# A feed-forward with two sums of weight blocks made out of place, its block products in another order, and its last round trips sent ahead of fetches

## The chip, the cores and the metric
The kernel runs on one core of one Trainium2 chip. Its time is the device time of one execution in microseconds (us); the number that counts is the median of several runs. The engines of a core are TensorE (PE, with its weight loads, PEld), VectorE (DVE), ScalarE (ACT), GpSimd (POOL) and SyncE (SP), which here does nothing but issue transfers (DMAs) to the core's 16 DMA engines.

## The reference
Activations are 256 x 1024 in float32. A first block has four layers, each x + 0.5 ffn1(x), x + mixer(x), x + 0.5 ffn2(x), with a gated delta rule, a stick-breaking or a sparse attention as the mixer; a second block of two layers with other mixers and a wider feed-forward follows. The change touches the eight feed-forwards of the first block:

```python
D_MODEL, D_FF = 1024, 2816
def swiglu(h, w_gu, w_down):
    gate, up = jnp.split(h @ w_gu, 2, axis=-1)
    return (jax.nn.silu(gate) * up) @ w_down
...
x = x + 0.5 * swiglu(rmsnorm(x, ffn1_norm[i]), ffn1_w_gu[i], ffn1_w_down[i])
...
x = x + 0.5 * swiglu(rmsnorm(x, ffn2_norm[i]), ffn2_w_gu[i], ffn2_w_down[i])
```

## The kernel before
**Weights.** All weights stream from HBM in pieces of 128 x 2048 numbers (1.05 MB, two DMAs of 512 KB, issued by SP in `sync_piece`, L3315) through a ring of five slots. A product in float32 is made of three matmuls: the weight is split into a high part (`hi`, ACT, L824) and a low part (`lo` = raw - hi, DVE, L862, written over `raw`), and PE multiplies hi, lo and hi with the high, the high and the low part of the activations (L476 to L478; L525 to L527 for block products). ACT and DVE split a piece three pieces ahead of PE (`AHEAD`); SP fills a slot again when PE has used the piece that was in it, five pieces back.

**A feed-forward's columns.** The gate and up weights are eleven columns of 256 + 256; a column is two pieces (half columns over the 1024 inputs), named (c, 0) and (c, 1). Columns 0 to 5 are plain. Columns 6 to 10 form a *unit* (`Plan.unit`, L312): three columns are plain, and two, 8 and 9, are taken as 2 x 2 blocks (two halves of the inputs by two columns) with a Strassen-Winograd scheme of seven products in place of eight. M1, M2 and M3 use a block as it is; the weights of the other four are sums of blocks, which DVE makes in float32 in the ring (`vector_sum`, L844):

```python
# block(c, h): column c, half h of the inputs; c = 8
M5 = block(c, 0) + e0       # e0: block(c+1, 0), the "aside", fetched to a buffer of its own (L3325)
M6 = block(c+1, 1) + M5
M4 = block(c, 1) + M6
M7 = block(c+1, 1) + e0
```

Each sum is made in place: the block is fetched to a ring slot, and the other term is added there. So M5 fetches the block that M1 has fetched already, and M7 the one that M3 fetches. SP issues the aside just ahead of M5's piece. ACT takes copies of some of the products from PSUM (snaps), and DVE adds them to the banks (mixes), which gives the four output blocks.

**The hidden blocks.** When a column is done, ACT and DVE make silu(gate) x up (L1332, L1352); DVE turns the block (L1200), POOL sends it to DRAM (L1212) and fetches it back transposed in four DMAs (L1216, `pool_hidden`); ACT and DVE split it (L1224, L1235). The down projection multiplies 22 such blocks, two of each column, by 6 + 6 pieces, once for each half of the outputs.

**Order.** The order on each engine is written by hand: a script of tokens for each engine (`FFN_PE`, `FFN_ACT`, `FFN_DVE`; `FFN_FIRST_...` for the first feed-forward, `FFN_LAST_...` for the last of the first block). W is the next piece or its split, and the other tokens (gate, flip, turn, add, mix, snap, next ...) the next step of that kind. Engines run their rows in order and wait for one another by semaphores.

Of the kernel before, what the change touches and what calls it, by code (L numbers as in the profile page):

```python
# [246 lines left out]
class Plan:  # L247


    def __init__(self, t, stages, lates):  # L250
        self.pieces, self.of, self.stage, self.pool, self.late, self.lates = [], {}, [], set(), set(), lates
        self.narrow = set()
        self.units, self.sums, self.asides = {}, {}, {}
# [38 lines left out]
    def ffn(self, t, name, i):  # L292
# [10 lines left out]
        for c in range(11):  # L303
            unit = next((c0 for c0 in UNITS if c0 <= c < c0 + 5), None)
            if unit is None:
                whole(c, 0)
# [4 lines left out]

    def unit(self, g, c0, src, whole):  # L312

        c, own = c0 + 2, {}
# [19 lines left out]
        self.sums.update({own["M5"]: ("aside", g, n), own["M6"]: ("sum", own["M5"]), own["M4"]: ("sum", own["M6"]), own["M7"]: ("aside", g, n)})  # L334
# [66 lines left out]
    def steps(self, p):  # L401
# [414 lines left out]
def scalar_split(k, plan, q):  # L816
    m = k.m
# [6 lines left out]
    k.e.activation(plan.part(m.hi, m, q), plan.part(m.raw, m, q), ACT.Copy).then_inc(*k.up("act_piece_hi", ("hi", q)))  # L824
# [12 lines left out]
def vector_sum(k, plan, q):  # L837

    m, other = k.m, plan.sums[q]
    k.wait_ge("landed", q)  # L840
    k.wait_ge(*other)
    x = m.raw[q % RING][:, :]
    y = m.raw[other[1] % RING][:, :] if other[0] == "sum" else ffn_room(m)["e0"][:, :]
    k.e.tensor_tensor(x, x, y, ALU.add).then_inc(*k.up("dve_piece_sum", ("sum", q)))  # L844


def vector_sums(k, plan, g):

    for _, own in plan.units[g]:
        for name in ("M5", "M6", "M4", "M7"):  # L850
            vector_sum(k, plan, own[name])
            yield


def vector_split(k, plan, q):
    m = k.m
    if plan.sums.get(q + 1) == ("sum", q):
        k.wait_ge("sum", q + 1)
# [3 lines left out]
    k.e.tensor_tensor(plan.part(m.lo, m, q), plan.part(m.raw, m, q), plan.part(m.hi, m, q).bitcast(F32), ALU.subtract).then_inc(  # L862
# [341 lines left out]
def pool_hidden(k, plan, si, nxt, script):  # L1204
# [3 lines left out]
    for c in range(f.chunks):  # L1208
# [2263 lines left out]
```

## Time and profile before
| | us |
|---|---|
| median of 3 runs (2863.96 to 2867.93) | 2867.24 |
| the profiled execution | 2865.28 |
| its span | 2863.5 |
| PE busy in the span | 2830.5 |
| DVE, ACT, POOL busy | 1966.8, 1636.1, 444.8 |
| mean granted clock of TensorE | 0.998 |

The span is what the profiler shows of the execution; all rows are of that one execution. PE's busy time is modelled from starts, so what it waits for is read from the gaps between starts and from the bracket at a row's end: the idle time before it, and what ended that. The eight feed-forwards are eight stages of the program, each with a stretch of plain columns, a unit and a down projection. The names of a row are those of the tiles: `raw`, `hi`, `lo` for the ring, `e` for the aside, `ps` for a PSUM bank, `sh` and `sl` for the sums of activations that some block products use, `hhb`, `hhr`, `hhh`, `hhl` for a hidden block before the round trip, behind it, and its two parts.

### The profile page before, as it was taken

What the parts mean: (1) busy time and instruction counts of PE and PEld (TensorE: products, weight loads), DVE (VectorE), ACT (ScalarE), POOL (GpSimd) and SP (SyncE); (2) the same over time, 40 slices, a digit from 0 to 9 for tenths busy, and PEclk for the clock granted to TensorE, in tenths of its full rate; (3) what the DMA queues carried; (4) which work ended last, traced back from release to release, by engine and by line L of the source; (5) the groups of instructions that cost most, each with busy time, mean ns of one, the idle gap of its engine ahead of it and who ended that gap; (6) DMA issues with size and microseconds to landing.
All of it is one profiled execution on the core that took longest, in us unless ns stands there. A gap on an engine that the chain in (4) does not pass through costs nothing. (4 is left out here: it accounts for less than half of the span.)

```text
span 2863.5 us, 36218 instructions
## 1 busy us (share of the span) xinstructions
PE 2830.5 (99%) x14207; PEld 2400.4 (84%) x14207; DVE 1966.8 (69%) x2300; ACT 1636.1 (57%) x2030; POOL 444.8 (16%) x724
## 2 busy tenths in 40 slices
PE   9999999999999999999999999999999999999998
PEld 7889888888988888888888898878888888888887
DVE  6868578677667768567767686676675765665764
ACT  5547755555464555565555487654566563566562
POOL 0304412021002112041201116111000020000020
PEclk9999999999999999999999999999999999999999
DMA  8964279697559779537869753596645696645694
GB/s 265 304 201 142 87 215 297 208 275 242 177 155 273 242 230 292 190 130 238 278 211 290 216 159 104 166 282 220 203 148 176 216 287 215 190 154 177 215 284 148
DMA packets 430842, 608.48 MB, mean 212 GB/s; under 512 B 21040, under 2 KB 282416, under 8 KB 430672
## 3 DMA queue, kind: packets, MB, share of 16 engines
q1 hardware_dynamic: 406416, 542.18, 60.1%
q0 software_dynamic: 23680, 62.95, 7.2%
q8 instruction: 112, 1.84, 0.3%
q10 hardware_dynamic: 576, 1.05, 0.1%
q14 instruction: 58, 0.48, 0.1%
HBM read 573.58 MB, written 32.51 MB: 212 GB/s over the span
## 5 line engine op out<-in xcount | busy, mean ns | idle before, releaser
L824 ACT ACTIVATE hi<-raw 128x2048 fp32r<-128x2048 f32 (+2 forms) x511 | 950.1, 1870 | 684.1 <-DMA raw<-in_ffn_w_gu 210.1
L862 DVE TENSOR_TENSOR lo<-raw,hi 128x2048 fp32r<-128x2048 f32 (+2 forms) x497 | 1098.3, 2229 | 277.8 <-ACT hi L824 276.2
L476 PE MATMUL ps<-hi,xh 128*128 128x512 f32 (+1 forms) x1952 | 766.9, 393 | 1.0 <-DVE lo L862 1.0
L478 PE MATMUL ps<-hi,xl 128*128 128x512 f32 (+1 forms) x1952 | 759.6, 389 | 0.0
L477 PE MATMUL ps<-lo,xh 128*128 128x512 f32 (+1 forms) x1952 | 759.0, 389 | 0.0
L478 PEld LDWEIGHTS ps<-hi,xl 128*128 128x128 f32 x1952 | 367.1, 188 | 76.0
L476 PEld LDWEIGHTS ps<-hi,xh 128*128 128x128 f32 x1952 | 367.5, 188 | 74.9 <-DVE lo L862 1.4
L477 PEld LDWEIGHTS ps<-lo,xh 128*128 128x128 f32 x1952 | 367.4, 188 | 72.7
L476 PE MATMUL ps<-hi,hhh 128*128 128x512 f32 x704 | 274.9, 390 | 0.6 <-DVE hhb L1352 0.6
L477 PE MATMUL ps<-lo,hhh 128*128 128x512 f32 x704 | 274.0, 389 | 0.0
L478 PE MATMUL ps<-hi,hhl 128*128 128x512 f32 x704 | 274.0, 389 | 0.0
L1216 POOL DMA_DIRECT2D hhr<-turned x352 | 191.4, 550 | 380.7 <-DMA turned<-hhf 371.7
L686 PE MATMUL ps<-xh,hi 128*128 128x256 f32 (+1 forms) x672 | 194.3, 289 | 2.7 <-DVE cin L1849 2.7
L688 PE MATMUL ps<-xh,lo 128*128 128x256 f32 (+1 forms) x672 | 189.9, 283 | 0.0
L687 PE MATMUL ps<-xl,hi 128*128 128x256 f32 (+1 forms) x672 | 189.9, 283 | 0.0
L1212 POOL DMA_DIRECT2D turned<-hhf x88 | 49.7, 565 | 798.5 <-DVE hhf L1200 798.5
L1352 DVE SCALAR_TENSOR_TENSOR hhb<-ps,st,sg 128x256 f32<-128x256 f32 x176 | 77.8, 477 | 119.4 <-ACT sg L1332 119.3
L476 PEld LDWEIGHTS ps<-hi,hhh 128*128 128x128 f32 x704 | 132.1, 188 | 28.6 <-DVE hhb L1352 1.0
L478 PEld LDWEIGHTS ps<-hi,hhl 128*128 128x128 f32 x704 | 132.1, 188 | 27.5
L477 PEld LDWEIGHTS ps<-lo,hhh 128*128 128x128 f32 x704 | 132.2, 188 | 27.1
L686 PEld LDWEIGHTS ps<-xh,hi 128*128 128x128 f32 (+1 forms) x672 | 127.1, 189 | 5.8 <-DVE cin L1849 3.1
L687 PEld LDWEIGHTS ps<-xl,hi 128*128 128x128 f32 (+1 forms) x672 | 127.2, 189 | 1.5 <-issue 1.0
(466 smaller groups left out, 3876.3 us busy)
## 6 DMA issues: line engine op xcount, KB each, us to landing
raw<-in_ffn_w_gu SPq DMA_DIRECT2D x396, 512.0 KB, 5.2
raw<-in_ffn_w_down SPq DMA_DIRECT2D x80, 1024.0 KB, 5.7
raw<-in_w_ff SPq DMA_DIRECT2D x64, 1024.0 KB, 5.6
raw<-in_w_in SPq DMA_DIRECT2D x60, 1024.0 KB, 5.3
raw<-in_gdn_w_in SPq DMA_DIRECT2D x32, 1024.0 KB, 5.6
turned<-hhf POOLq DMA_DIRECT2D x88, 256.0 KB, 4.5
hhr<-turned POOLq DMA_DIRECT2D x352, 64.0 KB, 4.2
raw<-in_sb_w_in SPq DMA_DIRECT2D x12, 1024.0 KB, 5.1
```

Source lines behind the costliest of these rows:

```text
L476: e.matmul(o, a1, r1, start=kk == 0, stop=False)
L477: e.matmul(o, a1, r2, start=False, stop=False)
L478: i = e.matmul(o, a2, r1, start=False, stop=kk == kts - 1)
L686: e.matmul(o, a1, x1, start=kk == 0 and q == 0, stop=False, skip_group_check=True)
L687: e.matmul(o, a1, x2, start=False, stop=False, skip_group_check=True)
L688: i3 = e.matmul(o, a2, x1, start=False, stop=kk == 7, skip_group_check=True)
L824: k.e.activation(plan.part(m.hi, m, q), plan.part(m.raw, m, q), ACT.Copy).then_inc(*k.up("act_piece_hi", ("hi", q)))
L862: k.e.tensor_tensor(plan.part(m.lo, m, q), plan.part(m.raw, m, q), plan.part(m.hi, m, q).bitcast(F32), ALU.subtract).then_inc(*k.up("dve_p ...
L1212: k.e.dma_start(k.t["turned"][c % 4, :, 0:f.n], f.flipped[c % f.turns][:, :]).then_inc(*k.up(f"dma_send{c % 3}", ("sent", g, c), by=16))
L1216: k.e.dma_start(f.raw[32 * b:32 * b + 32, c + 1, :].rearrange("i (a r) -> i a r", a=4), rows).then_inc(*k.up(f"dma_fetch{c % 3}", *([("fet ...
L1352: k.e.scalar_tensor_tensor(r["f"].put(c, t), b.ps[:, 256:512], m.st[:, 16 + t:17 + t], r["sg"][i][:, :], ALU.mult, ALU.mult).then_inc(*k.u ...
```

## The change
It has four parts.

- The blocks are columns 7 and 8 in place of 8 and 9, and the plain columns of the unit 6, 9 and 10. The order of pieces and products is now (6,0) M1 (6,1) M5 M6 M4 (9,0) M2 (9,1) M3 M7 (10,0) (10,1); it was (6,0) M1 (6,1) M5 M6 M4 (7,0) M2 (7,1) M7 (10,0) M3 (10,1).
- M5 and M7 have no fetch of their own. Sum M5 reads M1's block and the aside, and is written to M5's slot; M1's split (which overwrites M1's block) waits for it (`plan.ahead`). Sum M7 adds M3's block to the aside in the aside's own buffer, M3's split waits for it, and M7's split reads that buffer (`plan.beside`). M6 and M4 are summed in place as before.
- `pool_hidden` sends block c before it fetches block c - 1, from c = 7 on (in the feed-forwards of the first block only).
- The scripts are written anew: the same tokens, at other places. Two lines of one stand for them in the diff.

```diff
 def unit(self, g, c0, src, whole):
-        c, own = c0 + 2, {}
+        c, own = c0 + 1, {}
...
-            self.pieces.append(src(*at))
+            self.pieces.append(src(*at) if at else ((4, 2, 256), ()))
         whole(c0, 0)
         block("M1", c, 0)
         whole(c0, 1)
-        block("M5", c, 0)
+        block("M5")
         block("M6", c + 1, 1)
         block("M4", c, 1)
-        whole(c0 + 1, 0)
+        whole(c0 + 3, 0)
         block("M2", c, 1)
-        whole(c0 + 1, 1)
-        block("M7", c + 1, 1)
+        whole(c0 + 3, 1)
+        block("M3", c + 1, 1)
+        block("M7")
         whole(c0 + 4, 0)
-        block("M3", c + 1, 1)
         whole(c0 + 4, 1)
...
-MIXES = (("b", "M2", 0), ("d", "M4", 3), ("a", "M7", 1), ("e", "M3", 2))
+MIXES = (("b", "M2", 0), ("e", "M3", 2), ("d", "M4", 3), ("a", "M7", 1))
...
-def vector_sum(k, plan, q):
+def vector_sum(k, plan, g, n, q):
...
+    aside = ffn_room(m)["e0"][:, :]
+    if other is None:
+        k.wait_ge("aside", g, n)
+    else:
+        k.wait_ge("sum", p)
+    k.wait_ge("landed", p if other is None else other)
+    if q in plan.beside:
+        k.e.tensor_tensor(aside, aside, m.raw[p % RING][:, :], ALU.add)...
+    else:
+        k.wait_ge("used", q - RING)
+        x = aside if other is None else m.raw[other % RING][:, :]
+        k.e.tensor_tensor(m.raw[q % RING][:, :], x, m.raw[p % RING][:, :], ALU.add)...
...
 def vector_split(k, plan, q):
-    if plan.sums.get(q + 1) == ("sum", q):
-        k.wait_ge("sum", q + 1)
+    if q in plan.ahead:
+        k.wait_ge("sum", plan.ahead[q])
...
 def pool_hidden(k, plan, si, nxt, script):
+    ahead = 7 if si.name != "ff2" else f.chunks
+    for c in range(f.chunks):
+        send(c)
+        if c < ahead:
+            fetch(c)
+        elif c > ahead:
+            fetch(c - 1)
+    if ahead < f.chunks:
+        fetch(f.chunks - 1)
...
 FFN_DVE = """
-x1 gate W sums W W flip W W W W W W sums gate W turn flip W gate flip W W W W gate W turn W flip sums W gate W W W W W
+x1 gate W W W W sums W W sums flip W W gate W W W flip gate gate flip turn W W W W gate W W flip W turn W flip W sums
```

In the order of the built program, all in the unit of layer 0's second feed-forward, raw1 is M1's slot, raw2 that of (6,1), raw3 M5's, raw4 M6's, raw0 M4's, and e0 the aside. SP before:

```order
L3315 DMA raw1_13_62<-in_ffn2_w_gu 128x4x256 [waits pe_proj]
L3315 DMA raw1_13_62<-in_ffn2_w_gu 128x4x256
L3315 DMA raw2_16_65<-in_ffn2_w_gu 128x4x256 [waits pe_proj]
L3315 DMA raw2_16_65<-in_ffn2_w_gu 128x4x256
L3325 DMA e0_37_86<-in_ffn2_w_gu 128x4x256 [waits pe_proj]
L3325 DMA e0_37_86<-in_ffn2_w_gu 128x4x256
L3315 DMA raw3_19_68<-in_ffn2_w_gu 128x4x256 x2
L3315 DMA raw4_22_71<-in_ffn2_w_gu 128x4x256 [waits pe_proj]
L3315 DMA raw4_22_71<-in_ffn2_w_gu 128x4x256
```

SP now:

```order
L3346 DMA raw1_13_62<-in_ffn2_w_gu 128x4x256 [waits pe_proj]
L3346 DMA raw1_13_62<-in_ffn2_w_gu 128x4x256
L3346 DMA raw2_16_65<-in_ffn2_w_gu 128x4x256 [waits pe_proj]
L3346 DMA raw2_16_65<-in_ffn2_w_gu 128x4x256
L3356 DMA e0_37_86<-in_ffn2_w_gu 128x4x256 [waits pe_proj]
L3356 DMA e0_37_86<-in_ffn2_w_gu 128x4x256
L3346 DMA raw4_22_71<-in_ffn2_w_gu 128x4x256 [waits pe_proj]
L3346 DMA raw4_22_71<-in_ffn2_w_gu 128x4x256
L3346 DMA raw0_10_59<-in_ffn2_w_gu 128x4x256 [waits pe_proj]
L3346 DMA raw0_10_59<-in_ffn2_w_gu 128x4x256
```

The fetch to raw3 is gone; M6's and M4's follow the aside directly, each behind a wait for PE.

DVE before, from the split of (6,0) on:

```order
L862 TENSOR_TENSOR lo0_11_60<-raw0_10_59,hi0_12_61 128x2048 [waits act_piece_hi,dma_ring0]
L862 TENSOR_TENSOR lo1_14_63<-raw1_13_62,hi1_15_64 128x2048 [waits act_piece_hi,dma_ring1]
L862 TENSOR_TENSOR lo2_17_66<-raw2_16_65,hi2_18_67 128x2048 [waits act_piece_hi,dma_ring2]
L1352 SCALAR_TENSOR_TENSOR hhb1_29_78<-ps1,st_3_52,sg2_35_84 128x256 [waits dve_flip,act_ffn_silu]
L1352 SCALAR_TENSOR_TENSOR hhb1_29_78<-ps2,st_3_52,sg3_36_85 128x256 [waits act_ffn_silu]
L1200 STREAM_TRANSPOSE hhf1_31_80<-hhb0_28_77 128x512 [waits dma_send1,dve_ffn_hidden]
L1200 STREAM_TRANSPOSE hhf2_32_81<-hhb1_29_78 128x512 [waits dma_send2,dve_ffn_hidden]
L1235 TENSOR_TENSOR hhl_26_75<-hhr_27_76,hhh_25_74 128x512 [waits dve_turned_lo,act_turned_hi,dma_fetch2]
L844 TENSOR_TENSOR raw3_19_68<-raw3_19_68,e0_37_86 128x2048 [waits dma_aside,dma_ring3]
L844 TENSOR_TENSOR raw4_22_71<-raw4_22_71,raw3_19_68 128x2048 [waits dve_piece_sum,dma_ring4]
L862 TENSOR_TENSOR lo3_20_69<-raw3_19_68,hi3_21_70 128x2048 [waits act_piece_hi,dve_piece_sum]
```

DVE now, from the same split on:

```order
L880 TENSOR_TENSOR lo0_11_60<-raw0_10_59,hi0_12_61 128x2048 [waits act_piece_hi,dma_ring0]
L1218 STREAM_TRANSPOSE hhf1_31_80<-hhb0_28_77 128x512 [waits dma_send1,dve_ffn_hidden]
L622 TENSOR_TENSOR sl_38_87<-srawx_177_226,sh_40_89 128x2048 [waits act_x_sum]
L859 TENSOR_TENSOR raw3_19_68<-e0_37_86,raw1_13_62 128x2048 [waits pe_proj,dma_ring1,dma_aside]
L880 TENSOR_TENSOR lo1_14_63<-raw1_13_62,hi1_15_64 128x2048 [waits act_piece_hi,dve_piece_sum]
L880 TENSOR_TENSOR lo2_17_66<-raw2_16_65,hi2_18_67 128x2048 [waits act_piece_hi,dma_ring2]
L859 TENSOR_TENSOR raw4_22_71<-raw4_22_71,raw3_19_68 128x2048 [waits pe_proj,dma_ring4]
L880 TENSOR_TENSOR lo3_20_69<-raw3_19_68,hi3_21_70 128x2048 [waits act_piece_hi,dve_piece_sum]
L859 TENSOR_TENSOR raw0_10_59<-raw0_10_59,raw4_22_71 128x2048 [waits pe_proj,dma_ring0]
L880 TENSOR_TENSOR lo4_23_72<-raw4_22_71,hi4_24_73 128x2048 [waits act_piece_hi,dve_piece_sum]
L880 TENSOR_TENSOR lo0_11_60<-raw0_10_59,hi0_12_61 128x2048 [waits act_piece_hi]
```

Sum M5 has moved from behind three splits and some hidden-block work to ahead of lo1, M1's low part, which waits for it; the gates and flips that stood there stand elsewhere.

POOL before, in the first feed-forward, from the send of chunk 7 on (turned<-hhf is a send, hhr<-turned a fetch):

```order
L1212 DMA turned<-hhf1_31_80 128x512 [waits dma_fetch0,dve_flip]
L1216 DMA hhr_27_76<-turned 32x4x128 [waits dma_send1]
L1216 DMA hhr_27_76<-turned 32x4x128 x3
L1212 DMA turned<-hhf2_32_81 128x512 [waits dma_fetch1,dve_flip]
L1216 DMA hhr_27_76<-turned 32x4x128 [waits dma_send2]
L1216 DMA hhr_27_76<-turned 32x4x128 x3
```

POOL now:

```order
L1231 DMA turned<-hhf1_31_80 128x512 [waits dma_fetch0,dve_flip]
L1231 DMA turned<-hhf2_32_81 128x512 [waits dma_fetch1,dve_flip]
L1237 DMA hhr_27_76<-turned 32x4x128 [waits dma_send1]
L1237 DMA hhr_27_76<-turned 32x4x128 x3
L1231 DMA turned<-hhf0_30_79 128x512 [waits dma_fetch2,dve_flip]
L1237 DMA hhr_27_76<-turned 32x4x128 [waits dma_send2]
L1237 DMA hhr_27_76<-turned 32x4x128 x3
```

The sends of chunks 7 and 8 follow each other, and the fetch of 7 stands behind both.

## Rows read from the trace of the kernel before
**Rows 1.** The page's first part, busy time of each engine.
```profile
PE 2830.5 (99%) x14207; PEld 2400.4 (84%) x14207; DVE 1966.8 (69%) x2300; ACT 1636.1 (57%) x2030; POOL 444.8 (16%) x724
```

**Rows 2.** Stretches of one feed-forward: length, PE, PEld, DVE, ACT, POOL, clock, DMA, GB/s.
```profile
371.78:431.62 59.84, 59.84 (x265) 49.55 (x265) 42.09 (x36) 32.76 (x30) 10.99 (x20) 1.00 0.76 233
431.62:484.11 52.49, 52.03 (x229) 42.64 (x229) 45.34 (x38) 31.42 (x31) 11.49 (x21) 1.00 1.00 310
484.11:544.84 60.73, 60.73 (x273) 50.37 (x273) 35.88 (x30) 28.38 (x27) 7.62 (x14) 1.00 0.66 210
```

**Rows 3.** The same table, the seven other units, then the last down projection.
```profile
75.85:129.29 53.44, 52.26 (x229) 42.63 (x229) 49.20 (x44) 31.52 (x31) 16.36 (x30) 1.00 1.04 329
611.04:663.81 52.77, 52.02 (x230) 42.72 (x229) 46.30 (x38) 31.50 (x31) 11.49 (x21) 1.00 0.99 316
900.23:953.15 52.92, 51.99 (x230) 42.71 (x229) 45.94 (x38) 31.61 (x31) 11.50 (x21) 1.00 1.00 310
1080.35:1132.44 52.09, 52.09 (x230) 42.63 (x229) 45.45 (x38) 31.32 (x31) 11.49 (x21) 1.00 1.01 319
1350.46:1403.74 53.28, 52.05 (x229) 42.63 (x229) 45.53 (x38) 31.09 (x31) 11.49 (x21) 1.00 0.99 312
1530.68:1582.89 52.21, 52.04 (x230) 42.64 (x229) 45.45 (x38) 31.32 (x31) 11.49 (x21) 1.00 1.02 318
1885.24:1940.93 55.69, 52.51 (x228) 42.21 (x227) 47.33 (x38) 31.60 (x30) 10.94 (x20) 1.00 0.99 302
1940.93:2002.66 61.73, 61.12 (x274) 50.61 (x274) 38.89 (x35) 26.05 (x24) 7.62 (x14) 1.00 0.65 206
```

**Rows 4.** Timeline of PE, last down projection: start, length, instruction, [idle before, releaser].
```profile
1941.55 0.50 PE L476 MATMUL ps<-hi,hhh 128*128 128x512 f32 x1 [0.61 <-DVE hhb L1352]
```

**Rows 5.** Timeline of SP in the unit of layer 0's second feed-forward.
```profile
420.77 0.92 SPq L3315 DMA_DIRECT2D raw<-in_ffn_w_gu  x2
...
426.21 0.92 SPq L3325 DMA_DIRECT2D e<-in_ffn_w_gu  x2
...
427.17 1.06 SPq L3315 DMA_DIRECT2D raw<-in_ffn_w_gu  x2
...
431.65 0.92 SPq L3315 DMA_DIRECT2D raw<-in_ffn_w_gu  x2
...
437.09 1.32 SPq L3315 DMA_DIRECT2D raw<-in_ffn_w_gu  x2
```

**Rows 6.** Timeline of DVE in the same unit.
```profile
434.90 2.29 DVE L844 TENSOR_TENSOR raw<-raw,e 128x2048 f32<-128x2048 f32 x1 [0.47 <-DMA raw<-in_ffn_w_gu]
439.19 2.29 DVE L844 TENSOR_TENSOR raw<-raw,raw 128x2048 f32<-128x2048 f32 x1 [2.00 <-DMA raw<-in_ffn_w_gu]
441.52 2.29 DVE L862 TENSOR_TENSOR lo<-raw,hi 128x2048 fp32r<-128x2048 f32 x1
443.73 2.28 DVE L844 TENSOR_TENSOR raw<-raw,raw 128x2048 f32<-128x2048 f32 x1
446.05 4.49 DVE L862 TENSOR_TENSOR lo<-raw,hi 128x2048 fp32r<-128x2048 f32 x2
```

**Rows 7.** Timeline of ACT in the same unit.
```profile
427.07 1.92 ACT L824 ACTIVATE hi<-raw 128x2048 fp32r<-128x2048 f32 x1 [3.84 <-DMA raw<-in_ffn_w_gu]
```

**Rows 8.** DMA issues on the page: count, size, median us to landing.
```profile
raw<-in_ffn_w_gu SPq DMA_DIRECT2D x396, 512.0 KB, 5.2
```

**Rows 9.** Timelines of SP and DVE in the last feed-forward's unit.
```profile
1880.79 1.07 SPq L3315 DMA_DIRECT2D raw<-in_ffn_w_gu  x2
...
1891.22 2.29 DVE L844 TENSOR_TENSOR raw<-raw,e 128x2048 f32<-128x2048 f32 x1 [2.76 <-DMA raw<-in_ffn_w_gu]
```

**Rows 10.** Timeline of PE in the unit of layer 0's second feed-forward.
```profile
436.90 0.39 PE L525 MATMUL ps<-hi,xh 128*128 128x512 f32 x1
...
448.39 0.50 PE L525 MATMUL ps<-hi,sh 128*128 128x512 f32 x1 [0.46 <-DVE lo L862]
```

**Rows 11.** The page's costliest groups, hidden blocks: busy, mean ns, idle before.
```profile
L476 PE MATMUL ps<-hi,hhh 128*128 128x512 f32 x704 | 274.9, 390 | 0.6 <-DVE hhb L1352 0.6
```

More of the change, by code:

```diff
@@ L252, in __init__ @@
         self.narrow = set()
-        self.units, self.sums, self.asides = {}, {}, {}
+        self.units, self.sums, self.asides, self.ahead, self.beside = {}, {}, {}, {}, set()
         for g, (name, *arg) in enumerate(stages):
@@ L303, in ffn @@
         for c in range(11):
-            unit = next((c0 for c0 in UNITS if c0 <= c < c0 + 5), None)
+            unit = next((c0 for c0 in unit_starts(g) if c0 <= c < c0 + 5), None)
             if unit is None:
@@ L322, in unit @@
         whole(c0, 1)
-        block("M5", c, 0)
+        block("M5")
         block("M6", c + 1, 1)
         block("M4", c, 1)
-        whole(c0 + 1, 0)
+        whole(c0 + 3, 0)
         block("M2", c, 1)
-        whole(c0 + 1, 1)
-        block("M7", c + 1, 1)
+        whole(c0 + 3, 1)
+        block("M3", c + 1, 1)
+        block("M7")
         whole(c0 + 4, 0)
-        block("M3", c + 1, 1)
         whole(c0 + 4, 1)
         n = len(self.units[g])
-        self.sums.update({own["M5"]: ("aside", g, n), own["M6"]: ("sum", own["M5"]), own["M4"]: ("sum", own["M6"]), own["M7"]: ("aside", g, n)})
+        self.sums.update({own["M5"]: (own["M1"], None), own["M6"]: (own["M5"], own["M6"]), own["M4"]: (own["M6"], own["M4"]), own["M7"]: (own["M3"], None)})
+        for q in ("M5", "M6", "M4", "M7"):
+            self.ahead[self.sums[own[q]][0]] = own[q]
+        self.beside.add(own["M7"])
         self.asides[own["M5"]] = (g, n, src(c + 1, 0)[1])
@@ L545, in tensor_unit @@
         yield from product(name)
-    yield from whole(c0 + 1, 0)
+    yield from whole(c0 + 3, 0)
     yield from product("M2")
-    yield from whole(c0 + 1, 1)
+    yield from whole(c0 + 3, 1)
+    yield from product("M3")
     yield from product("M7")
     yield from whole(c0 + 4, 0)
-    yield from product("M3")
     yield from whole(c0 + 4, 1)
@@ L834, in vector_pieces @@
             yield
-def vector_sum(k, plan, q):
[L839 to L844, printed above, removed]
+def vector_sum(k, plan, g, n, q):
+    m, (p, other) = k.m, plan.sums[q]
+    aside = ffn_room(m)["e0"][:, :]
[5 more added lines that the diff above has]
+    if q in plan.beside:
+        k.e.tensor_tensor(aside, aside, m.raw[p % RING][:, :], ALU.add).then_inc(*k.up("dve_piece_sum", ("sum", q)))
+    else:
+        k.wait_ge("used", q - RING)
+        x = aside if other is None else m.raw[other % RING][:, :]
+        k.e.tensor_tensor(m.raw[q % RING][:, :], x, m.raw[p % RING][:, :], ALU.add).then_inc(*k.up("dve_piece_sum", ("sum", q)))
 def vector_sums(k, plan, g):
-    for _, own in plan.units[g]:
+    for n, (_, own) in enumerate(plan.units[g]):
         for name in ("M5", "M6", "M4", "M7"):
-            vector_sum(k, plan, own[name])
+            vector_sum(k, plan, g, n, own[name])
             yield
@@ L1207, in pool_hidden, with send @@
     n = f.n // 4
-    for c in range(f.chunks):
+    def send(c):
         k.wait_ge("flip", g, c)
@@ L1310, in pieces @@
         for c in range(11):
-            if c in UNITS:
-                yield from tensor_unit(k, plan, g, UNITS.index(c), r)
-            elif not any(c0 < c < c0 + 5 for c0 in UNITS):
+            if c in unit_starts(g):
+                yield from tensor_unit(k, plan, g, unit_starts(g).index(c), r)
+            elif not any(c0 < c < c0 + 5 for c0 in unit_starts(g)):
                 yield from tensor_rows(k, plan, ("gu", g, c), m.xh, m.xl, 8, 512, x_ready(si))
@@ L3321, in sync_aside @@
     if n:
-        k.wait_ge("sum", plan.units[g][n - 1][1]["M7"])
+        k.wait_ge("split", plan.units[g][n - 1][1]["M7"])
     view = ffn_room(k.m)["e0"].rearrange("p (a b c) -> p a b c", a=4, b=2)
```

67 lines of the change are left out of this document (37 added, 30 removed).

## The prediction
> **What bounds the kernel now.** I read the page first. TensorE (PE) is busy for 2830.5 of the 2863.5 us of the span [rows 1], so only the 33 us in which it isn't are to be had by a change that leaves the number of matmuls as it is. The table by stretches comes next, one stretch for each part of a feed-forward (here that of layer 0, the third stage): eleven half columns of ordinary work, then the unit (six half columns and seven block products), then the down projection [rows 2]. In the first, PE is busy for all of 59.84 us: 59.84 / 11 = 5.44 us for a half column, half of that, 2.72 us, for a block product. A unit without a wait would take 6 x 5.44 + 7 x 2.72 = 51.68 us. It takes 52.49, and the eight units take 52.49 [rows 2] and 53.44, 52.77, 52.92, 52.09, 53.28, 52.21, 55.69 [rows 3], in sum 424.89 us against 8 x 51.68 = 413.44. So 11.45 us are lost in the units. The last row of that table is the last feed-forward's down projection, 61.73 us [rows 3] where that of layer 0 takes 60.73 [rows 2]; one start there waits 0.61 us for a gate's product [rows 4]. That makes 12.45 us in reach, 0.43% of the time.
>
> The unit is also where the DMA engines are full: share 1.00 at 310 GB/s, against 0.76 before it and 0.66 behind it [rows 2]. SP's timeline shows why a fetch is late there. The aside block is issued at 426.21, M5's block at 427.17, M6's at 431.65 [rows 5]; the sums that need them start at 434.90 and 439.19, each released by a DMA [rows 6]. So M5's block takes 7.73 us from its first issue to its use, M6's 7.54. A piece that has the engines nearly for itself, half column (6,1), goes from 420.77 [rows 5] to 427.07, where ScalarE (ACT) takes it up [rows 7]: 6.3 us. The median of all ring DMAs is 5.2 us [rows 8]; with half of the 0.92 us of two issues [rows 5] a piece takes 5.66. In the last feed-forward M5's goes from 1880.79 to 1891.22, 10.4 us [rows 9]. From there VectorE (DVE) has a chain: sum M6, lo M5, sum M4, lo M6 from 439.19 to 448.34 [rows 6]; PE, done with M5's product, starts M6 at 448.39 after 0.46 us idle [rows 10].
>
> **The change part by part.** *Removed:* M5's and M7's fetch, two blocks of 1.05 MB in each of eight feed-forwards, 32 DMA issues. A unit moves 52.49 us x 310 GB/s = 16.3 MB; 14.2 remain, 274 GB/s over 51.68 us. That lies nearer the 310 at which transfers queue than the 233 at which PE never waits, so I expect a fetch in the unit to take about what the median says, 5.66 us, and not less.
>
> *Added, not in number but in place:* no sum, split, product or matmul more or fewer. But M1's low part must now wait until M1's block has been read for sum M5, and sum M5 waits for the aside. Before, lo M1 had no such wait. That is the change's price, and it stands on DVE, with lo (6,1), sum M6 and all that follows queued behind it. By hand, for this unit: the aside's first issue stays at 426.21 (a product's end frees it, as before), and lands at 426.21 + 5.66 = 431.87. DVE's operations of this size start 2.21 us apart where independent (441.52 to 443.73) and 2.33 where one needs the one before (439.19 to 441.52) [rows 6]. Sum M5 from 431.89, lo M1 to 436.51. PE wants M1 at 436.90 [rows 10]: free by 0.35, so the aside may take 6.0 us. Next lo (6,1), sum M6 (its block lands at 431.65 + 5.66 = 437.31, the chain comes to it at 438.64), lo M5, sum M4 (437.09 + 5.66 = 442.75 against 443.18), lo M6 from 445.51 to 447.80. PE wants M6 at 436.90 + 2.72 + 5.44 + 2.72 = 447.78: late by 0.06. So the loss of a unit as a function of the aside's time L is about L - 5.6 between 5.6 and 6.0, and (L - 6.0) + 0.4 above, in place of the 11.45 / 8 = 1.43 us that a unit loses now. At L = 5.66 it is 0.06, at the 6.3 of piece (6,1) 0.7. I take 0.25, near the median but with the spread of the eight: 2.0 us for all; the ends are 0 and 8 x 0.7 = 5.6.
>
> One page has a price for such a load. The Trainium skill ("DMA: Bandwidth & Descriptors", section Bandwidth, Measured) gives 6.15 us for 1 MB from HBM. Worked out from it as an estimate, L = 6.15 costs 0.55 us in each unit, 4.4 in all, and the time comes out 2.4 us later than mine. The row of piece (6,1) is on its side, the median on mine.
>
> *Moved:* M7 after M3, and the two half columns of column 10 behind both. Sum M7 now waits for M3's fetch, and M3's split for sum M7, but the ring fetches three pieces ahead (16 us at 5.44, 8 at 2.72), M3's block is two sums later than M4 was, and DVE has no chain there: nothing; if that cover were gone, each us by which M3 is late would be one on PE. Gates, flips and turns move to other gaps of DVE and ACT, which are busy for 45 and 31 of the 52 us [rows 2]: nothing.
>
> *Round trips:* from chunk 7 on POOL sends block c before it fetches c-1, so a fetch is later by the wait for the next flip, and the last by four fetch issues behind it (some 0.55 us each by POOL's 11.49 us for 21 [rows 2], 2.2 us). Block 7 is wanted 14/22 of the way through the first half of the down projection, 14/22 x 30.4 = 19.3 us after the unit. Now no matmul of the down projection waits for a fetched block at all: all 704 of that kind idle 0.6 us, released by the gate's product, not by a block [rows 11]. I take nothing; without the cover it would be at most 2.2 us a stage, 17.6 in all.
>
> *The last down projection:* the gate that it waits for belongs to column 9, now a whole column done earlier. I give it all of its 1.00; the least is 0, if column 8's gate takes its place.
>
> **Sum.** 12.45 - 2.0 = 10.4 us, from the profiled execution's 2865.28: 2854.9. The runs' median, 2867.24, is 2.0 above that execution: on it, 2856.8, and I say 2857. The likeliest's own range is a gain of 8 to 12.5: 2854.5 to 2859.5.
>
> **The rivals.**
> *The aside takes what (6,1) takes.* L between 6.15 and 6.7: loss 0.55 to 1.1 a unit, 4.4 to 8.8, gain 3.6 to 8: 2859 to 2864. For it: its only lone row in this unit is 6.3. Against: the median of 396.
> *Nothing is gained.* Fetches stay at about 7 us, because the round trips and the next fetches still share the engines: loss (1.0 + 0.4) x 8 = 11.2 against 12.45, a gain of 1.2: 2866. For it: 274 GB/s is not far from 310, and both fetches behind the aside are late now. Against: the aside is followed for 4.5 us by nothing on SP once M5's fetch is gone (427.17 to 431.65 [rows 5]).
> *Slower: M1's low part behind the aside.* In the units M5's fetch takes up to 10.4 us; if the aside, now on the path where PE waited for nothing, takes 9.1, half way between the rows 7.73 and 10.43, a unit loses 3.1 + 0.4 = 3.5, all eight 28, and the kernel is 28 - 12.45 = 15.5 us slower: 2883. It breaks even at L = 7.2 and is beyond 0.2% from 7.9. For it: row 10.43 is a fact. Against: that was M5's fetch with the aside ahead of it in the same queue, and it's the aside that goes first.
> That the change doesn't do what it says is out: 32 fetches are gone from SP's order.
>
> **How the numbers follow.** Two medians of this kernel closer than about 0.2%, 5.7 us, can't be told apart. Forecast 0.60, the aside at (6,1)'s time 0.20, nothing gained 0.13, slower 0.07. Faster by over 0.2% means below 2861.5: all of the first and over half of the second, 0.72. Slower is the last, 0.07; the rest, 0.21, is the same. The range: downward only the 2.0 us of residual waits and the scatter of the median (2863.96 to 2867.93) can help, 2852; upward it takes in the second case and the edge of the third, 2865, leaving out about 2 in 10, most of it above.
>
> **What would show it.** The stretches of the eight units at 51.7 to 52.3 us each with a DMA share near 0.88, and the last down projection at 60.73. The aside's sum released by a DMA less than 6 us after the aside's first issue, PE starting M1 with no idle time, and M6 with under 0.2. Steps fail so: M1's product idle on DVE's lo says that the aside is late (second to fourth case, by size); M6's idle on lo M6 with M1 on time says that a ring fetch is still slow; an idle block matmul in the down projection, released by the low part of a fetched block, says that the round trips have lost their cover. A unit at 51.7 with a time that doesn't fall would mean that the loss turned up outside the feed-forwards, and I would be wrong on all.

## The result, and the profile after

The changed kernel takes 2874.24 us (median of 18 runs, 2866.78 to 2887.23), the one before 2867.22 in the same runs: ratio 1.0027, 95% interval 1.0018 to 1.0037. It is slower by 7.0 us; forecast was 2857, at least 2852 and at most 2865. Its profiled execution took 2866.78 us, the shortest of the 18, so its rows understate the loss; the repeat (first experiment below) was profiled at 2873.71, near the median, and rows are taken from both.

Three lines of the page, as [rows 1, 8, 11] before:

```profile
PE 2831.0 (99%) x14207; PEld 2400.0 (84%) x14207; DVE 1964.5 (69%) x2300; ACT 1645.4 (57%) x2035; POOL 445.4 (16%) x724
...
L483 PE MATMUL ps<-hi,hhh 128*128 128x512 f32 x704 | 275.2, 391 | 1.3 <-DVE hhb L1383 0.8
...
raw<-in_ffn_w_gu SPq DMA_DIRECT2D x364, 512.0 KB, 5.0
```

PE's busy time is the same within 0.5 us; 32 issues fewer bring the median of a ring DMA from 5.2 to 5.0 us only; and ScalarE has 2035 instructions where it had 2030. The table by stretches, as [rows 2, 3]: the first feed-forward's plain columns, then its unit and three of the other seven, and the sum over nine rows (these columns and all eight units).

```profile
15.44:78.51 63.07, 60.14 (x266) 49.48 (x265) 39.57 (x35) 35.05 (x37) 11.09 (x20) 1.00 0.84 257
78.51:132.35 53.84, 52.26 (x228) 42.29 (x227) 49.17 (x39) 34.41 (x32) 6.03 (x11) 1.00 0.85 264
...
614.61:666.66 52.05, 51.98 (x229) 42.71 (x229) 50.02 (x37) 31.66 (x28) 10.78 (x20) 1.00 0.88 280
...
1352.68:1406.12 53.44, 52.26 (x229) 42.64 (x229) 49.65 (x36) 30.43 (x26) 9.77 (x18) 1.00 0.87 274
...
1888.38:1941.43 53.05, 52.26 (x228) 42.29 (x227) 48.81 (x35) 32.43 (x31) 8.22 (x15) 1.00 0.86 274
sum 484.38, PE 477.01 PEld 390.06 DVE 435.77 ACT 288.16 POOL 87.08; mean PE 53.00 PEld 43.34 DVE 48.42 ACT 32.02 POOL 9.68
```

The units sum to 484.38 - 63.07 = 421.31 us: 3.6 less than before, where I had forecast 9.5 less. The DMA share in them fell to 0.85 to 0.90, as forecast. And the plain columns of the first stage, which I hadn't looked at, take 63.07; before they took 59.90:

```profile
15.95:75.85 59.90, 59.90 (x266) 49.56 (x265) 41.58 (x33) 35.95 (x37) 6.17 (x11) 1.00 0.83 258
```

This is where they lose it, on VectorE and then on PE, at the third piece:

```profile
16.61 2.29 DVE L610 TENSOR_TENSOR xsum<-xh,xl 128x2048 f32<-128x2048 f32 x1
18.93 0.69 DVE L614 TENSOR_TENSOR srawx<-xsum 128x512 f32<-128x512 f32 x1
...
20.86 0.69 DVE L619 TENSOR_TENSOR srawx<-xsum,srawx 128x512 f32<-128x512 f32 x1
21.47 4.49 DVE L880 TENSOR_TENSOR lo<-raw,hi 128x2048 fp32r<-128x2048 f32 x2
```
```profile
23.81 0.50 PE L483 MATMUL ps<-hi,xh 128*128 128x512 f32 x1 [2.93 <-DVE lo L880]
```

The sums of activations (xsum, srawx: five operations, from 16.61 to 21.55) stand ahead of the low part of (1,0). The new script of the first feed-forward begins with their token; before it stood further on.

Inside a unit the chain is the one forecast. One of the three units in which PE waits for M1's low part, that of layer 2's second feed-forward; SP, DVE and PE (as [rows 5, 6, 10]):

```profile
1347.27 0.92 SPq L3356 DMA_DIRECT2D e<-in_ffn_w_gu  x2
```
```profile
1354.53 2.29 DVE L859 TENSOR_TENSOR raw<-e,raw 128x2048 f32<-128x2048 f32 x1 [3.31 <-DMA e<-in_ffn_w_gu]
1356.86 4.49 DVE L880 TENSOR_TENSOR lo<-raw,hi 128x2048 fp32r<-128x2048 f32 x2
```
```profile
1359.30 0.47 PE L532 MATMUL ps<-hi,xh 128*128 128x512 f32 x1 [1.18 <-DVE lo L880]
```

The aside's sum starts 7.26 us after its first issue, released by the aside; lo M1 follows, and PE has waited 1.18 us for it.

Behind the last feed-forward, ScalarE:

```profile
1996.12 1.28 ACT L1078 ACT_TABLE_LOAD   x1
1997.77 0.29 ACT L1078 ACTIVATE st<-st,const 128x1 f32<-128x1 f32 x1 [0.37 <-DVE st L1104]
1998.08 1.28 ACT L1080 ACT_TABLE_LOAD   x1
1999.38 0.20 ACT L1080 ACTIVATE st<-st 128x1 f32<-128x1 f32 x1
...
2009.88 1.28 ACT L1080 ACT_TABLE_LOAD   x1
```
```profile
2000.51 0.63 PE L731 MATMUL ps<-const,x 128*128 128x128 f32 x4 [0.80 <-DVE x L1107]
2012.31 0.63 PE L731 MATMUL ps<-const,x 128*128 128x128 f32 x4 [1.16 <-DVE x L1107]
```

Each Ln (L1078) and each Exp (L1080) of the norm now loads a table first, 1.28 us each. The load ahead of Ln is hidden, since Ln waits for DVE at its end all the same. The one between them isn't: Exp starts 1.61 us after Ln, and the normed x, for which PE waits, comes later. Before, Exp followed Ln at once, 0.33 us after its start:

```profile
1997.06 0.29 ACT L1060 ACTIVATE st<-st,const 128x1 f32<-128x1 f32 x1 [0.65 <-DVE st L1086]
1997.39 0.20 ACT L1062 ACTIVATE st<-st 128x1 f32<-128x1 f32 x1
```

The typical execution loses more, and in another place: the eight down projections sum to 487.13 us before and 489.20 in this profile, but to 495.28 in the repeat. There, in layer 2's first feed-forward (as [rows 11]; first POOL, then DVE, ACT and PE):

```profile
1137.97 0.56 POOL L1231 DMA_DIRECT2D turned<-hhf  x1 [1.42 <-DVE hhf L1218]
...
1152.46 0.56 POOL L1231 DMA_DIRECT2D turned<-hhf  x1 [11.26 <-DVE hhf L1218]
1153.01 2.18 POOL L1237 DMA_DIRECT2D hhr<-turned  x4
1157.25 2.18 POOL L1237 DMA_DIRECT2D hhr<-turned  x4 [2.06 <-DMA turned<-hhf]
```
```profile
1148.04 0.69 DVE L1266 TENSOR_TENSOR hhl<-hhr,hhh 128x512 fp32r<-128x512 f32 x1 [4.91 <-ACT hhh L1255]
...
1150.86 0.69 DVE L1266 TENSOR_TENSOR hhl<-hhr,hhh 128x512 fp32r<-128x512 f32 x1
1151.46 0.71 DVE L1218 STREAM_TRANSPOSE hhf<-hhb 128x512 f32<-128x512 f32 x1
```
```profile
1145.52 1.92 ACT L832 ACTIVATE hi<-raw 128x2048 fp32r<-128x2048 f32 x1 [3.53 <-DMA raw<-in_ffn_w_down]
1147.34 0.61 ACT L1255 ACTIVATE hhh<-hhr 128x512 fp32r<-128x512 f32 x1
```
```profile
1161.66 0.50 PE L483 MATMUL ps<-hi,hhh 128*128 128x512 f32 x1 [0.94 <-DVE hhl L1266]
...
1166.66 0.47 PE L483 MATMUL ps<-hi,hhh 128*128 128x512 f32 x1 [1.98 <-DVE hhl L1266]
```

Block 9 is sent at 1137.97. Its fetch starts at 1153.01, since POOL sends block 10 first (1152.46) and waits 11.26 us for that block's flip. The flip (1151.46) stands on DVE behind the low parts of blocks 7 and 8 (1148.04, 1150.86). The first of them waits 4.91 us for ACT's high part of block 7 (1147.34), and that stands on ACT behind the split of a weight piece of the down projection, for whose transfer ACT waited 3.53 us (1145.52). So the last flip hung here on a weight fetch too. PE waits 0.94 us for block 9 and 1.98 for block 10. Now the flip comes 15.2 us after the unit's end (1136.24 in this profile); before, in the same place, it came 8.8 us after it (1132.44 [rows 3]):

```profile
1141.23 0.70 DVE L1200 STREAM_TRANSPOSE hhf<-hhb 128x512 f32<-128x512 f32 x1
```

### The profile page after: what moved, and what is told of

Its sections match the earlier page's. It is cut to its first block and busy times, and to the rows that moved or that the text cites. A ratio compares the mean times of both kernels' runs of the same rounds, so it can differ in the third digit from the quotient of the medians.

```text
span 2865.0 us, 36222 instructions
## 1 busy us (share of the span) xinstructions
PE 2831.0 (99%) x14207; PEld 2400.0 (84%) x14207; DVE 1964.5 (69%) x2300; ACT 1645.4 (57%) x2035; POOL 445.4 (16%) x724
## 5 line engine op out<-in xcount | busy, mean ns | idle before, releaser
L832 ACT ACTIVATE hi<-raw 128x2048 fp32r<-128x2048 f32 (+2 forms) x503 | 934.9, 1869 | 553.2 <-DMA raw<-in_ffn_w_down 128.9
L880 DVE TENSOR_TENSOR lo<-raw,hi 128x2048 fp32r<-128x2048 f32 (+1 forms) x489 | 1080.5, 2227 | 231.2 <-ACT hi L832 230.2
L483 PE MATMUL ps<-hi,xh 128*128 128x512 f32 (+1 forms) x1952 | 766.6, 393 | 3.0 <-DVE lo L880 2.9
L483 PEld LDWEIGHTS ps<-hi,xh 128*128 128x128 f32 x1952 | 367.3, 188 | 76.7 <-DVE lo L880 3.4
L483 PE MATMUL ps<-hi,hhh 128*128 128x512 f32 x704 | 275.2, 391 | 1.3 <-DVE hhb L1383 0.8
L483 PEld LDWEIGHTS ps<-hi,hhh 128*128 128x128 f32 x704 | 132.1, 188 | 30.4 <-DVE hhb L1383 1.7
L1363 ACT ACTIVATE sg<-ps,st 128x256 f32<-128x256 f32 x176 | 77.8, 469 | 114.4 <-PE ps L485 105.8
```

What stands on the lines that cost most here:

```text
L483: e.matmul(o, a1, r1, start=kk == 0, stop=False)
L832: k.e.activation(plan.part(m.hi, m, q), raw, ACT.Copy).then_inc(*k.up("act_piece_hi", ("hi", q)))
L880: k.e.tensor_tensor(plan.part(m.lo, m, q), raw, plan.part(m.hi, m, q).bitcast(F32), ALU.subtract).then_inc(*k.up("dve_piece_lo", ("split", ...
L1363: k.e.activation(r["sg"][i][:, :], b.ps[:, 0:256], ACT.Silu, scale=m.st[:, 16 + t:17 + t]).then_inc(*k.up("act_ffn_silu", ("silu", g, c, t)))
```

## The experiments

All times are medians; each group of runs had its own of the kernel before (2867.2 to 2868.2 us). Ratios are to the kernel before. "Units" and "downs" are sums over the eight in the run's own profile; the first stage's plain columns are called "columns". The edits shown are cut to the tokens around the change.

| | us | ratio, 95% | profiled at | columns | units | downs |
|---|---|---|---|---|---|---|
| before | 2867.2 | | 2865.28 | 59.90 | 424.89 | 487.13 |
| changed | 2874.2 | 1.0018-1.0037 | 2866.78 | 63.07 | 421.31 | 489.20 |
| e1 | 2872.6 | 1.0003-1.0028 | 2873.71 | 64.69 | 420.21 | 495.28 |
| e2 | 2869.4 | 0.9989-1.0014 | 2869.54 | 60.08 | 421.88 | 492.87 |
| e3 | 2870.5 | 0.9992-1.0020 | 2868.10 | 64.10 | 420.26 | 491.29 |
| e4 | 2872.2 | 1.0006-1.0038 | 2879.60 | 64.06 | 426.25 | 491.82 |
| e5 | 2880.0 | 1.0027-1.0056 | 2879.65 | 64.51 | 418.63 | 502.66 |
| e6 | 2868.5 | 0.9999-1.0017 | 2873.13 | 64.48 | 420.79 | 487.89 |
| e7 | 2862.8 | 0.9969-0.9991 | 2863.63 | 60.11 | 423.93 | 487.43 |
| e8 | 2893.5 | 1.0072-1.0099 | 2890.38 | 64.33 | 432.87 | 494.86 |
| e9 | 2864.1 | 0.9971-0.9995 | 2865.23 | 60.26 | 423.06 | 488.26 |
| e10 | 2873.0 | 0.9998-1.0030 | 2861.26 | 59.86 | 418.83 | 490.34 |
| e11 | 2858.5 | 0.9957-0.9981 | 2855.87 | 59.84 | 417.02 | 487.84 |

The intervals of e2, e3 and e6 overlap that of e1, which has 12 runs; those of e2 and e6 lie below that of the changed kernel's 18 runs, and that of e3 just reaches into it. So each single repair rests on its rows, and the times agree in size.

**e1, the changed kernel again.**

> The changed kernel once more, for a second profile and as the control of the three beside it. Its 18 runs so far have a median of 2874.2 us, 7.0 above the kernel before, but the profiled one took 2866.8, 1.5 above. Theory A (three places pay: the sums of activations stand ahead of the first stage's splits, 3.1 us; M1's low part waits for the aside, 3.5 us in the profiled run and more in others; ScalarE's tables are loaded four more times behind the last feed-forward, 2.3 us): the time is 2870 to 2878; the first stage's gap at the third piece is 3.1 again and the two behind the last feed-forward 1.0 and 1.3, while the waits on M1 differ from run to run and are longer in a longer run. Rival B (the loss is spread, in the clock or in transfers all over the program): the three places cost the same as in the first profile, and a longer run is longer elsewhere.

Theory A's three places are there again, but it had missed the largest: 6 of the 7 us by which this profile exceeds the first are in the downs. PE's waits for M1 are shorter in this longer run, 2.0 us in all against 3.5 (from start to start: what the distance of two matmuls' starts exceeds the usual by), and not longer; on that rival B was right. The columns lose 1.6 us more than in the first profile by the clock (see the end).

**e2, the sums of activations behind the first splits.**

```diff
 FFN_FIRST_DVE
-sums x1 W sums W W W W squares W W W W squares squares W gate
+x1 W W W W W sums squares W W W sums W squares squares W gate
```

> The changed kernel with one line of VectorE's script for the first feed-forward changed: the two first steps of the sums of activations (five operations, 4.9 us) stand behind the splits of the next pieces again, not ahead of them. Theory A: the gap of 3.1 us ahead of PE's third piece (at 20.9 us) goes, the plain columns of the first stage take 59.9 in place of 63.1 us, and the kernel is 3 us faster than the changed one. Rival B: the piece waits for its own transfer instead (the lone start of all transfers at the program's begin), the gap stays over 1.5 us and nothing is gained.

The gap is gone and the columns are at 60.08; 3.2 us below e1. Theory A.

**e3, the table's load behind the last silu.**

```diff
 FFN_LAST_ACT
-W W W turn W W W norm W W gate turn sums
+W W W turn W W W W W gate turn sums
...
-gate W W turn W W W W
+gate W W turn norm W W W W
```

> The changed kernel with one token of ScalarE's script for the last feed-forward moved back: the step that loads the table of Ln and Exp ahead of time stands behind the last silu again, not among them. Theory A: 52 table loads in place of 57, none between Ln and Exp behind the last feed-forward, the gaps of 0.96 and 1.32 us of PE there go, 2.3 us gained against the changed kernel. Rival B: PE waits there for its own last products' norm anyway, and less than 0.7 us is gained.

No loads at L1078 and L1080, PE's two gaps there are gone, 2.2 us below e1: theory A by the rows; the time alone would not show it.

**e4, the aside one piece earlier.**

```diff
-self.asides[own["M5"]] = (g, n, ...)
+self.asides[own["M5"] - 1] = (g, n, ...)
```

> The changed kernel with the aside fetched one piece earlier, ahead of (6,1) and not behind it, 5.4 us sooner. Theory A: M1 never waits for the aside (its gaps of 1.72, 1.34 and 0.41 us go), M6's of 0.2 to 0.7 us go too since the sums start sooner, the eight units sum to 414 to 416 us in place of 421.3, and the time falls by 4 to 9 us against the changed kernel, more than by either of the other two. Rival B: transfers are full in the unit whatever is fetched first, so piece (6,1) or M6 is late in the aside's place, the units stay at 419 or more and less than 2 us is gained.

Rival B: M1 doesn't wait any more, but M6 does, 1.1 to 2.3 us from start to start in seven units, and the units are at 426.25. M6's block is the next limit. Layer 1's first unit, M6's issue on SP, then sum M6 on DVE:

```profile
614.04 0.92 SPq L3346 DMA_DIRECT2D raw<-in_ffn_w_gu  x2
```
```profile
621.07 2.29 DVE L859 TENSOR_TENSOR raw<-raw,raw 128x2048 f32<-128x2048 f32 x1 [1.83 <-DMA raw<-in_ffn_w_gu]
```

The sum waits for the DMA and starts 7.0 us after the first issue of that piece, where [rows 5, 6] had 7.54 in another unit. On average of eight, M6's block took 7.55 us from its first issue before and 6.9 in the changed kernel: the two fetches less brought it 0.7 us, not the 1.9 of my sum.

**e5 and e6, the two halves of the late round trip.**

```diff
 e5: pool_hidden
-    ahead = 7 if si.name != "ff2" else f.chunks
+    ahead = f.chunks
 e6: FFN_DVE (the others likewise)
-gate turn turn W turn W flip W turn W W turn
+gate flip turn turn W turn W W turn W W turn
```

> The changed kernel with POOL's round trips in the old order in the feed-forwards (each block fetched before the next one is sent). In its repeat the down projections took 495.3 us in sum, 8.2 more than before, by matmuls that wait for hidden blocks 9 and 10. Theory A (two things together: the fetch of block 9 now stands on POOL behind the send of 10, and the flip of 10 now stands on VectorE behind the low parts of blocks 7 and 8, some 9 us later than before): with the old order block 9 is in time, but block 10, sent as late as now, still isn't; the down projections sum to 489 to 493 us, and 2 to 5 us are gained against the changed kernel. Rival B (POOL's order alone is the cause): they sum to under 488 and 6 to 8 us are gained. Rival C (transfers of round trips are only slower, whatever the order): over 493, nothing gained.

> The changed kernel with POOL's new order, but the flip of the last hidden block straight behind its gate on VectorE, ahead of the low parts of blocks 6, 7 and 8 (three scripts, one token each). Theory A: send 10 goes out 9 us earlier, and with it the fetches of 9 and 10; the down projections sum to 486 to 488 us and 5 to 8 us are gained against the changed kernel. Rival B (POOL's order is the cause): block 9's fetch is late still behind send 10, they sum to 490 or more. Rival C: as for the old order, nothing gained.

e6: the downs are at 487.89, where all profiles with the late flip and POOL's new order have 489.20 to 495.28, and the time is 4.2 us below e1, a little less than A's 5 to 8. The late flip is the cause, as A says. (This profile took 4.7 us more than the median of its runs; what it took more lies outside the stretches of the table and wasn't followed.) e5 missed on the other side: with the old order and the late flip the downs are worst of all, three of them 4.4 to 6.4 us too long:

```profile
133.04:200.12 67.08, 63.16 (x275) 51.58 (x275) 36.31 (x34) 26.55 (x28) 13.07 (x24) 0.97 0.61 188
495.45:556.18 60.73, 60.73 (x273) 50.38 (x273) 35.81 (x33) 27.95 (x28) 8.34 (x16) 1.00 0.65 209
964.03:1029.17 65.14, 62.60 (x274) 51.43 (x273) 36.03 (x33) 27.81 (x28) 8.46 (x16) 0.97 0.61 195
1416.94:1482.53 65.59, 62.71 (x274) 51.36 (x273) 36.15 (x33) 30.03 (x31) 9.05 (x17) 0.97 0.64 195
```

So sending ahead isn't what harms; it softens the late flip. That rests on the downs: e5 has six runs, and its interval overlaps that of the changed kernel.

**e7, the three repairs together** (the edits of e2, e3 and e6).

> The changed kernel with three repairs of scripts at once: the sums of activations behind the first splits, the table of Ln and Exp loaded behind the last silu, the last flip straight behind its gate. Theory A (they add): first stage's plain columns 60.0 us, 52 table loads, down projections 486 to 488 us; 10 to 13 us less than the changed kernel (2872.6), so 2860 to 2863 and 0.15 to 0.25% faster than the kernel before. Rival B (a wait removed shows the next): 2865 to 2868, no difference from the kernel before.

They add: 9.9 us below e1, 0.1 to 0.3% faster than before. With scripts repaired, the change gains. Where, this profile doesn't show: its units are only 1.0 us shorter than before, and with columns and downs it is 0.5. In its first unit alone 4.0 us are lost, where the aside took 8.2 us, M1 waited 2.1, and the granted clock was 0.57 and 0.58 in the two stretches of 2 us behind that wait.

**e8, M5's block fetched again.**

```diff
-block("M5")
+block("M5", c, 0)
...
-own["M5"]: (own["M1"], None)
+own["M5"]: (own["M5"], None)
```
and in the scripts sum M5 behind two more splits.

> The changed kernel with M5's block fetched again to M5's slot and the aside added there, so that M1's low part waits for no sum; sum M5 stands behind the low parts of M1 and (6,1), as before the change. M7 keeps its new form. Theory A: no start of M1 waits (0.3 to 1.9 us in one to four units of each profile of the changed kernel), M6 waits 0.6 to 1.1 us in nearly each unit as in the kernel before, and the units sum to 423 to 426 us, against 420 to 422: making M5 out of place is worth 3 to 5 us in the units, and the kernel is 2 to 5 us slower than the changed one. Rival B (the one fetch less doesn't matter; the units are shorter because of M7 and the new order): the units stay at 420 to 422 and the time doesn't change.

Theory A's direction, but 12.7 us in the units in place of 3 to 5, and 20.9 in time in place of 2 to 5; where the other 8 lie wasn't followed. M6's block takes 9.1 us on average from its first issue, 7.55 before the change (with the same fetch ahead of it) and 6.9 in the changed kernel. So something else is slower in the changed kernel. Its scripts let round trips run beside M6's block: in seven units (all but the first) nine transfers of blocks 3 and 4 do (a send is one, a fetch four), where before it was one or two in six of them. The next run moves them in the six middle units.

**e9, these round trips moved.**

```diff
 FFN_DVE (FFN_FIRST_DVE likewise, for blocks 2 and 3), on e7
-flip gate gate flip turn W W W W gate W W flip W turn W flip W sums
+flip gate gate flip flip turn W W W W gate W W W turn W W sums
...
-gate W flip W W gate
+gate W flip flip W W gate
```

> The kernel with the three repairs, and the flips of hidden blocks 3 and 4 (in the first feed-forward 2 and 3) moved on VectorE so that their round trips don't run beside the fetches of the aside and of M6: 3 goes one column earlier, 4 behind the sums. The last feed-forward is left as it is, as a control. In the changed kernel's profiles the aside takes 5.1 to 7.8 us and M6's block 5.4 to 8.4, beside up to nine transfers of round trips. Theory A (the changed scripts put these trips there, and so took back most of what the two fetches less had freed): aside and M6 come 0.5 to 1 us sooner in seven units, M1's and M6's waits go nearly all, the seven units sum to 362 to 366 us in place of 371.0, and the kernel is 4 to 8 us faster than with the three repairs alone (2862.8). Rival B (the fetches take that long anyway): times of aside and M6 as before, under 2 us gained.

Half right. In the six middle units (the second to the seventh) no round trip runs beside M6's block any more, and it lands 5.4 to 6.3 us after the first issue (6.4 to 8.1 in e7; the last unit, not edited, 6.7 as 6.8). But the trip of block 3 now runs beside the aside, which takes 6.0 to 7.2 us there from its first issue (5.5 to 6.5 in e7), M1 waits for it in four of the six, and nothing is gained.

**e10, the repairs with POOL's old order** (the edit of e5 on e7).

> The kernel with the three repairs, and POOL's round trips in the old order: each block fetched before the next is sent. With the late flip the old order cost more than the new one (down projections 502.7 us in sum against 495.3). Theory A (only the late flip was harmful; with the flip in time either order hides the trips): the down projections sum to 486 to 488 us as with the new order, and the time is within 2 us of the three repairs alone (2862.8). Rival B (the new order is worth something by itself): they sum to over 489 and the kernel is over 2 us slower. Rival C (the new order is harmful by itself): over 2 us faster.

10 us slower than e7: rival B, the new order is worth about that much by itself (the two intervals don't meet). Where it goes is open: this profile was the shortest of its 12 runs (2861.26; median 2873), and shows one long wait alone, in the first down projection (3.2 us for block 10).

**e11, round trips moved and the aside early** (e4's edit on e9).

> The kernel of e9 (three repairs, round trips moved away from M6's fetch) with the aside also fetched one piece earlier, as in e4. In e4 M1 was on time but M6 waited 1.1 to 2.3 us in seven units, its block landing 6.5 to 8.4 us after the issue beside round trips; in e9 that block lands in 5.4 to 6.3 us, but the aside has become later (5.6 to 6.7) and M1 waits. Theory A (two limits, each hidden by the other: the aside for M1, M6's own fetch beside round trips for M6; only both together shorten a unit): M1 and M6 wait under 0.3 us in the six middle units, these sum to 310.5 to 313 us in place of 316.7 (e9), and the kernel takes 2857 to 2861 us. Rival B (the unit is bound by VectorE's chain or by a full queue, whatever is moved): the six units stay at 315 or more, M6 waits again, and the time stays at 2863 to 2866.

Theory A, and the fastest version: 2858.5 us, 0.2 to 0.4% below the kernel before. (The 5.6 to 6.7 us that I expected from e9 for the aside count from its second issue; from the first they are the 6.0 to 7.2 above.) Five of the six middle units have no wait at all; the first of them loses 1.3 us, nearly all at M7, which waits there for a snap of ACT:

```profile
430.97:483.95 52.98, 51.97 (x230) 42.72 (x229) 47.81 (x37) 33.10 (x30) 9.30 (x17) 1.00 0.85 270
610.91:662.59 51.68, 51.68 (x230) 42.79 (x229) 47.77 (x36) 32.96 (x29) 10.47 (x20) 1.00 0.87 281
899.04:950.72 51.68, 51.68 (x229) 42.79 (x229) 47.51 (x36) 32.34 (x28) 9.79 (x18) 1.00 0.86 277
...
1526.09:1577.77 51.68, 51.68 (x230) 42.79 (x229) 47.50 (x36) 32.30 (x29) 9.95 (x19) 1.00 0.88 280
```

51.68 us is the sum of six half columns and seven products. In these six units M6's block lands 5.2 to 5.7 us after its first issue, with at most one transfer of a round trip beside it; the aside, with nine beside it, takes 6.3 to 7.8, but is issued a piece earlier. e4 and e9 alone gained nothing; e11 is 5.6 us below e9. The intervals of these two overlap; the rows decide, with 311.4 us for the six units in place of 316.7. (The early aside on e7, without e9's trips, was not run.)

## Why the prediction was wrong

The likeliest case was a gain of 10.4 us; measured is a loss of 7.0, more than the 5.7 that I took for a difference, and on the side to which I gave 0.07. By the steps:

- **"Gates, flips and turns move to other gaps of DVE and ACT, which are busy for 45 and 31 of the 52 us [rows 2]: nothing."** This step failed, and most of the error is here. I took it from the busy share of one stretch and didn't go through the new scripts token by token. Three tokens sit where a chain hangs on them: the sums of activations at the first stage (4.8 us by e1's rows, 3.2 by e2's time), the table's load (2.2 by e3), and the last flip, next. The first two the sentence doesn't even name: they had no term in my sum.
- **"Round trips: ... I take nothing."** Failed. I checked when block 7 is wanted (19.3 us after the unit) and that no matmul waited before; blocks 9 and 10 were the ones to check, with the flip of 10 on DVE. The new order of POOL, which I had as the risk, is a gain (e5 against e1, e10 against e7); the flip that it waits for isn't (4.2 us, e6). The bound of 17.6 us that I gave without the cover did hold it.
- **"L = 5.66 ... I take 0.25"** for a unit. Here the mechanism was right and the sizes were not. The function of L held: the aside of layer 2's second feed-forward, 7.24 us from first issue to landing, should cost 7.24 - 6.0 + 0.4 = 1.6 us, and that unit lost 53.44 - 51.68 = 1.76. In the six units of both profiles in which the aside took 6.2 us or more, PE's wait for M1 is L - 5.9 from start to start, within 0.02 us (0.30 us at 6.20, 1.72 at 7.62). L was too small: 6.2 us on average in both profiles. The median of all ring DMAs was the wrong row for it; the aside's own eight fetches before the change took 5.6 to 6.6 us, 6.0 on average. M6's block was too small as well, 6.9 us where the sum has 5.66; 5.66 is about what it takes where no round trip runs beside it (e9, e11). With the measured L the function gives 5.2 us for the eight units of the first profile; they lose 7.9, not 2.0, of the 11.45 that were lost; three units in which M6's block took 7.1 to 7.5 us have about 1 of the rest, and 1.6 wasn't followed. So 3.6 us are gained there, not 9.5.
- That M7 behind M3 costs nothing held: neither product waits in either profile of the changed kernel. Before, M7 waited in three units, 0.3 to 1.4 us from start to start; my account of the 11.45 us had put all on M5 and M6.
- **"The last down projection ... all of its 1.00"** failed too: 62.46 in this profile (61.73 before). The wait for a gate's product stayed, 0.8 us idle (the page's line of L483 above) where it was 0.6, so nothing of the 1.00 came; and 0.96 from start to start is one of the two waits behind the table loads.
- Of the rivals, the slower one named M1's low part behind the aside at 28 us. M1 does wait (1.18 us in the rows above), but that is not what turned the sign: the units are shorter than before in every profile of the changed order but those of e4 and e8.

The sum by e1's rows: columns +4.8, units -4.7, downs +8.2 (with 0.96 of the table loads in it), the other table wait +1.3: +9.6; its profile is 8.4 us above the one before. The difference lies outside these stretches and wasn't followed.

On the tables, the Trainium skill ("ScalarE: Activation LUTs", section Table sets: the hidden batching unit) counts one load for Ln followed by Exp, since one set has both. The trace agrees before the change, where no load stands at Ln or Exp behind the load ahead of time. In the changed kernel it doesn't: a silu comes after that load (the silu's line has nine loads where it had eight), and each Ln and each Exp then loads a table of its own, 1.28 us apiece. Which sets these are the trace doesn't say.

## What to carry to other kernels

Where orders are written by hand, read every moved token as an instruction in the queue of its engine: what it waits for, and who stands behind it; a step that costs nothing in work (a table's load, a flip of 0.7 us) can hold a chain. A busy share of 87% doesn't say that a gap is where the moved step now stands. And where two fetches are each just in time, moving one shows the other: only both together shorten the stage (e4, e9, e11).

## What the runs showed of the hardware

A wait of TensorE of about 3 us can bring its granted clock down, and doesn't each time. PE idled for 2.9 us at 21 us in both profiles of the changed kernel. In the repeat the granted clock then fell to 0.50, the lower of its two levels (1.2 GHz), for some microseconds; in the first profile it stayed at 1.00. First three stretches of the repeat, then one of the first profile:

```profile
24.00:26.00 2.00, 2.00 (x7) 1.66 (x8) 2.00 (x1) 1.61 (x1) 0.00 (x0) 0.80 1.10 348
26.00:28.00 2.00, 2.00 (x6) 1.52 (x6) 1.70 (x2) 0.89 (x2) 0.00 (x0) 0.50 1.10 348
28.00:30.00 2.00, 2.00 (x9) 1.60 (x8) 1.27 (x2) 1.33 (x1) 0.00 (x0) 0.85 0.77 242
```
```profile
26.00:28.00 2.00, 2.00 (x10) 1.68 (x9) 1.69 (x1) 0.90 (x2) 0.00 (x0) 1.00 1.13 354
```

That is 64.69 - 63.07 = 1.6 us more for the same stall. In the five other profiles that have it (e3 to e6 and e8) the clock fell too, and the columns have a mean of 0.97. In e5 the three long downs have a mean clock of 0.97 behind waits of 2.7 to 3.2 us (from start to start); the others, 1.00. In e10 it stayed at 1.00 in the first down, behind a wait of 3.2 us counted likewise:

```profile
128.55:193.21 64.66, 61.36 (x275) 50.50 (x275) 35.80 (x33) 25.94 (x28) 13.13 (x24) 1.00 0.65 195
```

The wait of 2.9 us so cost up to 64.69 - 59.90 = 4.8 us. It may be part of why the changed kernel's runs spread more (2867 to 2887 us) than those before beside them (2863 to 2877): the longest has a mean granted clock of 0.996, the shortest 0.998. No run separates this from longer waits.
